# Moving the SBUF buffers of a float32 two-block kernel to multiples of 256 bytes

### Which function is being tuned?

```python
def first_block(x, ...):
    h = layer_norm(x, ln_in_g, ln_in_b)
    u = h @ w_in[l]
    u_glu, z, xbc, dt_raw, gate_a, gate_b = split_in(u)
    y_a = conformer_branch(u_glu, ...)          # 31-tap convolution, layer norm, @ w_conv_out
    y_b = ssd_branch(z, xbc, dt_raw, ...)       # chunked state space, @ w_ssm_out
    mix = (jax.nn.sigmoid(gate_a) * y_a + jax.nn.sigmoid(gate_b) * y_b) @ w_o[l]
    h = layer_norm(DN_ALPHA * h + mix, ...)
    ffn = conv_ffn(h, w_ffn_up[l], ..., w_ffn_down[l])
    return layer_norm(DN_ALPHA * h + ffn, ...)

def second_block(x, meta_tokens, ...):          # 16 meta positions go first: L = 528
    for l in range(2):
        proj = rmsnorm(h) @ w_in[l]             # queries, keys, values and a gated convolution
        h = h + rmsnorm(y @ w_out[l], mix_post_g[l])
        f = jnp.square(jax.nn.relu(rmsnorm(h) @ w_up[l])) @ w_down[l]
        h = h + rmsnorm(f, mlp_post_g[l])
    return h[:, N_META:]
```

### Which lines change?

Every fixed buffer's size is rounded up to 256 bytes, the first begins at 1280 instead of 1152, `R` and the offset `H0` of `hres` are rounded to 256. The three small buffers `mu`, `std`, `rstd` stay packed. No instruction is changed in kind or number. By the sizes in the code, the starts are, modulo 256:

| buffer | before | after |
| --- | --- | --- |
| `raw`, `whi`, `wlo`, `ahi`, `alo` | 160 | 0 |
| region from `R` (`fhi`, `f2hi`, `yn_hi`, `hres`, ...) | 96 | 0 |

Inside them one tile follows another by 2048 bytes (512 columns) or 2112 bytes (528); the second half of a tile of 528 begins 1056 bytes behind the first.

```diff
-        top = [1152]
+        top = [1280]

         def fixed(name, n, dt=F32):
             at = top[0]
-            top[0] += 4 * n
+            top[0] += 4 * n + (-4 * n) % 256
             return nc.alloc_sbuf_tensor_at(name, [P, n], dt, offset=at)
...
-        mu, std, rstd = fixed("mu", L), fixed("std", L), fixed("rstd", L)
-        R = top[0]
+        mu, std, rstd = (nc.alloc_sbuf_tensor_at(name, [P, L], F32, offset=top[0] + 4 * L * j)
+                         for j, name in enumerate(("mu", "std", "rstd")))
+        R = top[0] + 12 * L + (-12 * L) % 256
...
-        H0 = (R_END - R - 4 * KD * L) // 32 * 32
+        H0 = (R_END - R - 4 * KD * L) // 256 * 256
```

### Where does the old version spend its time?

One profiled execution on the slowest core, in us unless ns is written; L12 is line 12 of the kernel. 1 busy time (PEld: TensorE's weight loads), 2 busy tenths in 40 slices (PEclk: granted clock), 3 DMA queues, 4 the chain that ended last, 5 costly groups with the idle time before them and its releaser, 6 DMA issues.

```text
span 2467.3 us, 33893 instructions
## 1 busy us (share of the span) xinstructions
PE 2255.1 (91%) x12362; PEld 1927.1 (78%) x12362; DVE 1465.5 (59%) x1690; ACT 1014.3 (41%) x1391; POOL 129.6 (5%) x77
## 2 busy tenths in 40 slices
PE   6998999968998899999789879999988988999996
PEld 3776777756775788888689879999988976788885
DVE  6757888799865556554566456225446655632544
ACT  5456666552342555532525443223222454422321
POOL 0000000023000000000200020000010002000000
PEclk9999999988998899999799889999989989999998
DMA  3222222212222122233211112222222111222221
GB/s 137 93 98 83 94 84 98 86 51 85 88 84 86 51 102 95 92 136 136 73 69 52 39 65 88 101 85 85 92 79 89 52 35 69 86 102 85 102 87 50
DMA packets 34493, 207.45 MB, mean 84 GB/s; under 512 B 4802, under 2 KB 4802, under 8 KB 10980
## 3 DMA queue, kind: packets, MB, share of 16 engines
q1 hardware_dynamic: 28128, 194.66, 22.5%
q10 hardware_dynamic: 6276, 11.57, 1.6%
HBM read 204.05 MB, written 2.17 MB: 84 GB/s over the span
## 4 chain that ended last, share of the span: by engine, by line
PE 72%; DVE 14%; DVEq 7%; ACT 4%; issue 3%; ACTq 1%; DMA 0%
PE PS L478 22%; PE PS L482 22%; PE PS L480 22%; DVEq L1565 2%; DVE vout L1572 2%; PE PS L793 1%; PE PS L819 1%; ACT whi L887 1%; DVE wlo L1378 1%; DVEq L1466 1%; DVE hres L1467 1%; DVE zres L1465 1%; DVE rstd L1457 1%; DVEq L1502 1%; DVE xbc L1498 1%
## 5 line engine op out<-in xcount | busy, mean ns | idle before, releaser
L478 PE MATMUL PS<-ahi,whi 128*128 128x512 f32 (+1 forms) x2472 | 761.1, 348 | 73.4 <-DVE alo L1451 38.0
L480 PE MATMUL PS<-alo,whi 128*128 128x512 f32 (+1 forms) x2472 | 747.8, 343 | 0.0
L482 PE MATMUL PS<-ahi,wlo 128*128 128x512 f32 (+1 forms) x2472 | 746.8, 343 | 0.0
L1378 DVE TENSOR_TENSOR wlo<-raw,whi 128x2048 fp32r<-128x2048 f32 x176 | 404.1, 2296 | 514.6 <-ACT whi L887 514.6
L887 ACT ACTIVATE whi<-raw 128x2048 fp32r<-128x2048 f32 x179 | 342.8, 1915 | 738.8 <-PE PS L482 733.7
L478 PEld LDWEIGHTS PS<-ahi,whi 128*128 128x128 f32 x2472 | 434.1, 192 | 145.5 <-issue 81.2
L480 PEld LDWEIGHTS PS<-alo,whi 128*128 128x128 f32 x2472 | 432.6, 192 | 51.9 <-issue 1.9
L482 PEld LDWEIGHTS PS<-ahi,wlo 128*128 128x128 f32 x2472 | 432.0, 192 | 51.8
L480 PE MATMUL PS<-f2lo,whi 128*128 128x264 f32 (+1 forms) x768 | 205.8, 322 | 0.0
L482 PE MATMUL PS<-f2hi,wlo 128*128 128x264 f32 (+1 forms) x768 | 205.6, 322 | 0.0
L478 PE MATMUL PS<-f2hi,whi 128*128 128x264 f32 (+1 forms) x768 | 205.4, 322 | 0.0
(11 more groups left out here) (251 smaller groups left out, 2652.2 us busy)
## 6 DMA issues: line engine op xcount, KB each, us to landing
raw<-weights SPq DMA_DIRECT2D x181, 1024.0 KB, 4.9
acs_b<-acs_rows ACTq DMA_DIRECT2D x34, 256.0 KB, 3.3
const<-const ACTq DMA_DIRECT2D x2, 1232.0 KB, 5.3
x_in<-x_t SPq DMA_DIRECT2D x4, 512.0 KB, 5.2
out_t<-hres SPq DMA_DIRECT2D x8, 256.0 KB, 2.0
cols<-columns SPq DMA_DIRECT2D x1, 385.0 KB, 6.7
const<-const SPq DMA_DIRECT2D x1, 256.0 KB, 6.8
acs_rows<-dtt ACTq DMA_DIRECT2D x1, 64.0 KB
```

The costliest lines, as they stand in the source:

```text
L478: nc.tensor.matmul(o, wh, h, start=first, stop=False)
L480: nc.tensor.matmul(o, wh, h, start=False, stop=False)
L482: mm = nc.tensor.matmul(out[j], wl, hi[j], start=False, stop=last)
L1378: v.tensor_tensor(wlo[s][:, :], raw[s][:, :], whi[s][:, :].bitcast(F32), ALU.subtract).then_inc(lo_ready, 1)
```

### What were the times without the change?

| what | before |
| --- | --- |
| device time, median of 3 | 2469.78 us (2468.7 to 2470.69) |
| profiled execution, its own time | 2469.13 us |
| its span | 2467.3 us |
| TensorE busy with matmuls | 2255.1 us (91%), 12362 records |
| TensorE weight loads (overlap) | 1927.1 us (78%) |
| VectorE busy | 1465.5 us (59%) |
| ScalarE busy | 1014.3 us (41%) |
| GpSimd busy | 129.6 us (5%) |
| chain that ended last | TensorE 72%, VectorE 14% |
| mean granted clock | 0.958 |

### What was expected?

TensorE was taken to bound the kernel where float32 matmul stages run full. Gains of 12, 7, 22, 4 and 0 us summed to 45, lowered to 38 us as likeliest: 2432 us, between 2398 and 2462.

### Faster or slower?

Run time stayed within half a per cent, down by 0.40%.

The kernel takes 2459.37 us (median of six runs, 2458.29 to 2460.84) against 2469.60 us before (six runs beside them): 0.9960 of the time, 95% interval 0.9948 to 0.9971, so 10.2 us less. The profiled execution's span is 2456.5 us, before 2467.3 us.

The account below looks back on a forecast made before the run.

Parts of the forecast that it names:

- matmuls run full and set the time: Float32 matmul stages: TensorE bounds them where they run full, busy all 123 us from 2159 to 2282 us, VectorE 37.25.
- the start of the moving operand matters: 512-column matmuls: 226.7 ns each from `ahi` at 160, 232.9 from `fhi` at 96, modulo 256 bytes.
- an aligned 512-column matmul takes 219 ns: Estimate for full-rate 512-column matmuls with the moving operand aligned, against 226.7 ns from `ahi` and 232.9 from `fhi`.
- one half that pays 18 and one that pays 5: 264-column stages: of 11.7 ns average overhead, about 18 if starting at 32 modulo 64, about 5 at multiples of 64.
- The first block's stages from `ahi`: About 1,500 full-rate matmuls from `ahi` in the first block gain 8 ns each, 12 us.
- `ffn_down` was to gain 7 us: Some 500 matmuls of `ffn_down` gain 14 ns each, 7 us.
- The last layer was to gain 22 us: 1,700 matmuls in the last layer gain 13 ns each, 22 us.
- All starved stages: Stages where a faster matmul is only partly seen: 1,500 more matmuls, worth 17 us, of which 4 us counted.
- The 264-column stages: Stages with 264-column matmuls: their halves only swap starts, so the gain is 0.
- The low case: Aligned may be no better than 160, so only the 6 ns of `R` are left, about 12 us gained.
- likeliest case: Whole kernel: 38 us less, set below the 45 us sum; 2432 us, with faster given 0.76.
- The slow side: Start at 0 costs what 96 costs: about 3,000 matmuls from `ahi` lose 6 ns, near 2486 us; slower 0.10.

### Why was the prediction right in direction and wrong in size?

The main cause of the measured 10 us is one move: the region `R` came to lie at the same offset modulo 256 bytes as the weights, and so each 512-column matmul that reads its moving operand from `R` starts 226.7 ns after the one before instead of 233.3 ns. With `R` alone moved by 64 bytes in the old kernel, to the weights' old offset of 160, the kernel took 2460.15 us; the whole change took 2459.37 us. With everything at 96, the very offset that had been slow, it took 2459.00 us; with only the weights moved away, 2483.31 us. All four follow the distance between weights and moving operand, and no buffer's own address.

**That matmuls run full and set the time: right.** In the stretch from 2159 to 2282 us TensorE was busy throughout, before and after, and 541 matmul records fit where 530 had.

**That the start of the moving operand matters: the reading was incomplete.** The prediction compared 226.7 ns from `ahi`, at 160, with 232.9 ns from `fhi`, at 96, and took the difference as that of two starts. But the weights began at 160 too. The comparison had two differences in it, and the one that counted, the distance to the weights (0 against 192), was not seen. So the direction came out right partly by luck: `R` gained not because 96 is a slow start and 0 a fast one, but because rounding everything to 256 brought `R` to the weights' offset. With everything at 96 the matmuls from `R` take 227.0 ns.

**The step that failed: that an aligned 512-column matmul takes 219 ns.** It came from the 264-column stages: 11.7 ns over 110, put down to one half that pays 18 and one that pays 5. No such cheap half is in the trace: from 1560 to 1600 us after the change the intervals average 122.6 ns in one half and 122.1 in the other, and single ones run from 116 to 128 ns. Measured at 512 columns were 226.7 ns, whatever common offset was tried (0, 96, 160), and 219 ns nowhere at full rate.

**The sum, term by term.** The first block's stages from `ahi` were to gain 12 us and gained nothing at full rate: they already stood at distance 0, with 226.7 ns before and after, and `ffn_up` went from 247.01 to 246.18 us. `ffn_down` was to gain 7 us and gained 3.0. The last layer was to gain 22 us and gained 5.0 net: 5.1 in its two stages from `f2hi`, and nothing in those from `ahi`, which there begin 64 bytes into the tile and step by 2112 bytes, so that the distance goes round 64, 128, 192, 0 before and after alike. The last of them, 384 matmuls, takes 88.72 us before and 88.76 after, 231.6 and 231.7 ns from start to start; even its one block in four at distance 0 takes 230.0 ns. All starved stages together were to give 4 us of a possible 17; those of them that read `R` gave 6.3, but of the 2.57 us in the convolution output only 1.00, and of the 2.43 in the state-space output only 0.31, came with everything at 96, so some of that is scatter.

**The 264-column stages: 0 was right.** They took 93.8 us a stage before (one 93.3) and 93.85 after. The reason given, that the halves only swap, was half of it: with either start their distances go round all the multiples of 32 below 256.

**The low case was the right one.** The prediction named "aligned may be no better than 160", with about 12 us left, and put the likeliest case at 38 us all the same. The count of matmuls says what was to be had: 2,064 matmuls from `R` times 6.6 ns are 13.6 us. The stages from `R` gave 14.4 us, three stages gave 5.7 us back in which the granted clock fell to half behind a pause, and the rest of the span was 2.1 us shorter. Two of these three took as long as before when everything lay at 96 (49.91 and 48.85 us), so their loss does not come from the distance; the third, the attention stage, took 168.12 us there as well, and its loss stays open.

**The slow side did not come.** The prediction's strongest way to a slower kernel was that a start at 0 costs what 96 cost. It cost `ahi` nothing: 226.7 ns, as at 160. With the weights alone moved away from it, `ahi` at the same start of 0 takes 234.7 ns. The time named for that case, 2486 us, is also 2 us below its own terms: 3,000 matmuls times 6 ns are 18 us on 2470.

### What carries over to other kernels?

Where matmuls follow each other with a new weight load each, compare the starts of weights and moving operand modulo 256 bytes before aligning anything: here equal offsets gave 226.7 ns for 512 columns and unequal ones 232 to 235, and aligning all to 256 helped only because it made them equal. A tile step that is no multiple of 256 (2112 bytes here) takes the tiles through unequal offsets, however the buffer begins: 231.7 ns on average here. And a row that is fast at one address proves nothing on that address while another operand shares it: ask what else differs between the two rows.

### What did the runs show of the hardware?

The distance between the two operands of TensorE, the weights and the moving one, has a price. By distance modulo 256, at full clock and 512 columns, one 30-matmul stretch each: 0 gives 226.7 ns (three common offsets), 32 gives 233.3, 128 gives 232.3, 160 gives 234.3 to 234.7, 192 gives 233.3. With only the low half of the weights moved, from 0 to 96, it is 232.3, and all passes share it. The order among the unequal distances is not settled: at 128 the two stages from `f2hi` in the last layer took 88.99 and 89.36 us, 232.4 and 233.3 ns a matmul. Nor does the price add up operand by operand: with only `wlo` moved, the last layer's second stage from `ahi`, where the offset changes from tile to tile, took 88.14 us against 88.76 after the change.

The weight loads run under the matmuls. The timeline of all engines after the change, in the `fhi` stage, shows a load beginning with the matmul before its own:

```profile
1100.21 0.39 PE L483 MATMUL PS<-fhi,wlo 128*128 128x512 f32 x1
1100.21 0.19 PEld L479 LDWEIGHTS PS<-fhi,whi 128*128 128x128 f32 x1
1100.43 0.39 PE L479 MATMUL PS<-fhi,whi 128*128 128x512 f32 x1
```

TensorE thus reads both from SBUF at once, and a collision of the two reads would explain a price by distance; that was argued and not shown, and the run in which only `wlo` was moved shows that it is no toll on the single matmul whose weights are off. How the price comes about stays open, as does whether the last 13 ns over 213.3 belong to it.

The Trainium skill, in "TensorE: Matmul & The Clock Gate" under "Step-by-step: what each phase is for", says that TensorE has "two independent read ports", one for the streaming operand and one for the weight load. Here the two streams are not independent in time: with the moving operands untouched, the weights' place changed the interval from 226.7 to 234.3 ns. The same section of the Trainium skill gives 512 / 2.4 + 2.5, about 216 ns, for back-to-back matmuls of 512 columns. The measurement differs: no stage of 512 columns here, each with a weight load before every matmul, averaged below 226 ns.

VectorE and ScalarE took practically the same time at either alignment: the low split 2296 ns before and 2291 after, the copy that feeds it 1915 ns in both.
